# The causal convolution of the Mamba-2 branch, computed on GpSimd in place of VectorE

### What does this kernel compute?

```python
def causal_depthwise_conv(u, w, bias):          # u: (1, 512, 768), w: (4, 768)
    out = lax.conv_general_dilated(u, w[:, None, :], window_strides=(1,),
                                   padding=[(w.shape[0] - 1, 0)],
                                   dimension_numbers=('NWC', 'WIO', 'NWC'),
                                   feature_group_count=ch)
    return out + bias
...
xbc = jax.nn.silu(causal_depthwise_conv(xbc, conv_w, conv_b))
```

### What does the change do?

VectorE's item "conv" is dropped, and GpSimd computes the six groups one after the other, at the place in its program where it has prepared its first block of decay rows. A multiply-add on VectorE (`scalar_tensor_tensor`) becomes a multiply into the buffer `flat` and an addition to `stt`. GpSimd waits until the group's projection has been copied out of its bank, and until the squash of the group before has read `stt`.

```diff
@@ GpSimd
             spread(0)
+            for s in range(6):
+                pool.wait_ge(free[s % 4], turn(s % 4, ("block", 3 + s // 4)) + 1)
+                if s:
+                    pool.wait_ge(xbc_done, s)
+                step(g.tensor_scalar(stt[:, :], xbc[:, s, 0:T], hcol[:, 24 + s:25 + s], hcol[:, 48 + s:49 + s],
+                                     ALU.mult, ALU.add))
+                for j in range(1, SSM_CONV):
+                    step(g.tensor_scalar(flat[:, :], xbc[:, s, j:j + T], hcol[:, 24 + 6 * j + s:25 + 6 * j + s], None,
+                                         ALU.mult))
+                    step(g.tensor_tensor(stt[:, :], stt[:, :], flat[:, :], ALU.add),
+                         *((conv_done, s + 1) if j == SSM_CONV - 1 else ()))
             for i in range(NT):
@@ VectorE
-                elif kind == "conv":
-                    s = it[1]
-                    dve.wait_ge(masks_done, 1)
-                    dve.wait_ge(free[s % 4], turn(s % 4, ("block", 3 + s // 4)) + 1)
-                    c = stt[:, :]
-                    step(v.tensor_scalar(c, xbc[:, s, 0:T], hcol[:, 24 + s:25 + s], hcol[:, 48 + s:49 + s],
-                                         ALU.mult, ALU.add))
-                    for j in range(1, SSM_CONV):
-                        w = hcol[:, 24 + 6 * j + s:25 + 6 * j + s]
-                        ins = v.scalar_tensor_tensor(out=c, in0=xbc[:, s, j:j + T], scalar=w, in1=c,
-                                                     op0=ALU.mult, op1=ALU.add)
-                        step(ins, *((conv_done, s + 1) if j == SSM_CONV - 1 else ()))
```

### Where does the old version spend its time?

How to read it: one execution, slowest core, us unless ns; L and a number is a source line. 1 busy time by engine, 2 the same in 40 slices (tenths; PEclk the granted TensorE clock), 3 DMA queues, 4 the chain that set the end, 5 groups by cost and what they waited for, 6 DMA issues and landing times.

```text
span 917.7 us, 11182 instructions
## 1 busy us (share of the span) xinstructions
PE 843.7 (92%) x4072; PEld 668.1 (73%) x4072; DVE 574.4 (63%) x641; ACT 466.7 (51%) x543; POOL 110.1 (12%) x107
## 2 busy tenths in 40 slices
PE   2999999999999899999999998279999999989983
PEld 2667776777877678888888885168888888867762
DVE  5646438862745876324533517649899889877880
ACT  5454535463445352321322313057887888777860
POOL 5310000000000110100000100012232223222100
PEclk9999999999999899999999999679999999999996
DMA  6421112212112112222326584859999999999981
GB/s 196 145 89 50 46 60 80 92 47 92 47 46 92 38 55 92 92 92 92 96 94 217 172 302 165 309 184 322 374 371 351 376 371 364 362 372 371 370 270 24
DMA packets 85177, 169.38 MB, mean 185 GB/s; under 512 B 8761, under 2 KB 9874, under 8 KB 85138
## 3 DMA queue, kind: packets, MB, share of 16 engines
q1 hardware_dynamic: 76080, 145.89, 45.0%
q0 software_dynamic: 4896, 17.83, 7.4%
q10 hardware_dynamic: 4162, 5.13, 1.7%
HBM read 155.21 MB, written 13.63 MB: 184 GB/s over the span
## 4 chain that ended last, share of the span: by engine, by line
PE 56%; DMA 27%; DVE 9%; ACT 3%; issue 3%; SPq 0%; POOL 0%; DVEq 0%; ACTq 0%; POOLq 0%
PE bank L1763 16%; PE bank L1765 15%; PE bank L1764 15%; DMA mstage<-in_w_exp_down 10%; DMA mstage<-in_w_exp_up 9%; DMA mstage<-in_w_exp_gate 7%; PE bank L1874 1%; DVE stt L1410 1%; PE bank L1905 1%; PE bank L2084 1%; PE bank L1890 1%; ACT whi L673 1%; DVE wlo L686 1%; PE bank L1862 1%; PE bank L2006 1%
## 5 line engine op out<-in xcount | busy, mean ns | idle before, releaser
L686 DVE TENSOR_TENSOR wlo<-mstage,whi 128x2048 fp32r<-128x2048 f32 x96 | 218.6, 2291 | 42.0 <-ACT whi L673 41.3
L673 ACT ACTIVATE whi<-mstage 128x2048 fp32r<-128x2048 f32 x96 | 184.0, 1918 | 49.6 <-PE bank L1765 31.9
L686 DVE TENSOR_TENSOR wlo<-stage,whi 128x2048 fp32r<-128x2048 f32 (+1 forms) x40 | 90.8, 2273 | 107.1 <-ACT whi L673 106.6
L1763 PE MATMUL bank<-hTh,whi 128*128 128x512 f32 x368 | 149.5, 406 | 0.0
L1765 PE MATMUL bank<-hTh,wlo 128*128 128x512 f32 x368 | 144.0, 391 | 0.0
L1764 PE MATMUL bank<-hTl,whi 128*128 128x512 f32 x368 | 143.8, 391 | 0.0
L673 ACT ACTIVATE whi<-stage 128x2048 fp32r<-128x2048 f32 (+1 forms) x40 | 74.9, 1873 | 80.6 <-PE bank L1765 74.8
L1763 PE MATMUL bank<-whi,xTh 128*128 128x512 f32 x256 | 104.1, 406 | 1.9 <-DVE xTl L1705 1.8
L1765 PE MATMUL bank<-whi,xTl 128*128 128x512 f32 x256 | 101.0, 394 | 0.0
L1764 PE MATMUL bank<-wlo,xTh 128*128 128x512 f32 x256 | 100.8, 394 | 0.0
L1763 PEld LDWEIGHTS bank<-hTh,whi 128*128 128x128 f32 x368 | 69.5, 189 | 16.5 <-issue 2.8
(11 more groups left out here) (366 smaller groups left out, 1298.2 us busy)
## 6 DMA issues: line engine op xcount, KB each, us to landing
mstage<-in_w_exp_gate SPq DMA_DIRECT2D x32, 1024.0 KB, 11.7
mstage<-in_w_exp_up SPq DMA_DIRECT2D x32, 1024.0 KB, 13.9
mstage<-in_w_exp_down SPq DMA_DIRECT2D x32, 1024.0 KB, 12.3
stage<-in_w_in SPq DMA_DIRECT2D x28, 1024.0 KB, 5.0
stage<-in_w_branch SPq DMA_DIRECT2D x6, 1024.0 KB, 5.0
stage<-in_w_out SPq DMA_DIRECT2D x4, 1024.0 KB, 5.0
xin<-in_x SPq DMA_DIRECT2D x4, 512.0 KB, 5.5
x<-in_x SPq DMA_DIRECT2D x4, 512.0 KB, 7.3
```

What stands on the lines that cost most here:

```text
L673: nc.scalar.activation(whi[:, s, :, 0:n], source_of(u)[:, :, 0:n], ACT.Copy).then_inc(hi_ready, 1)
L686: nc.vector.tensor_tensor(wlo[:, s, :, 0:n], source_of(u)[:, :, 0:n], whi[:, s, :, 0:n].bitcast(F32), ALU.subtract).then_inc(lo_ready, 1)
L1763: t.matmul(out, lhs[0], rhs[0], start=start, stop=False)
```

### How fast was the old version?

| | |
|---|---|
| time, median of 3 runs | 920.07 us (917.47 to 920.16) |
| the profiled execution, its own time | 920.09 us |
| its span in the profile | 917.7 us |
| TensorE matmul busy | 843.7 us (92%) |
| VectorE busy | 574.4 us (63%) |
| ScalarE busy | 466.7 us (51%) |
| GpSimd busy | 110.1 us (12%); nothing between 100 and 240 us |
| convolution on VectorE | 6 scalings with bias of 548 ns, 18 multiply-adds of 752 ns, from 143.0 to 188.5 us |
| tanh after it on ScalarE | 6 of 633 ns, from 146.0 us |
| squash on VectorE | 6 of 690 ns, from 146.7 to 192.8 us |

### Faster or slower?

Run time went up by 2.2%.

| | changed kernel | kernel before |
|---|---|---|
| median, in the same comparison | 939.23 us (937.01 to 941.18, 4 runs) | 918.77 us (917.11 to 920.16, 4 runs) |
| the profiled execution, its own time | 937.69 us | 920.09 us |
| its span in the profile | 935.9 us | 917.7 us |
| matmul busy on TensorE | 849.6 us | 843.7 us |
| VectorE busy | 562.7 us | 574.4 us |

The ratio is 1.0223, with a 95% interval of 1.0187 to 1.0259: slower by 20 us.

A forecast was written before the change was run, and what follows sets the result against it. TensorE was taken as the bound where the change acts. GpSimd's late last groups would leave it waiting about 4 us longer: 920.1 + 4.1, or 924 us, slower; range 919 to 930.

The forecast's parts named there:

- the cost of a group: GpSimd's time for four scalings and three additions of 512 columns: about 7.8 us, 6.0 to 9.2, before contention with VectorE.
- the sum: Last two groups end near 194.5 us, 5.2 late; less 1.1 slack, TensorE waits about 4 us longer: 920.1 + 4.1.
- nothing would: After the attention, nothing takes the delay back, because TensorE and then the expert weights' transfers run without slack.
- 1.4 between them: One tanh and squash between the last two GpSimd groups, put at 1.4 us.
- the halved row: GpSimd's addition of 512 columns, put at about 0.95 us by halving the 1890 ns row for 1024 columns.
- The first four find their squash a schedule step or more away, and hide.: In the attention, GpSimd's first four groups cost no wait; only the last two come late.
- Earlier waits vanish inside that one and don't add.: TensorE's earlier waits disappear inside the one behind the last group, about 4 us later than before.
- If the two engines slow each other: Side case: VectorE and GpSimd contend, a group takes 9 to 10 us, and the kernel 927 to 929 us.
- the small waits of before: TensorE's 2.0 us in two pieces, waiting for ScalarE's exponentials; freeing VectorE gives back those and hardly more.

### Why was the prediction wrong?

The prediction was 924 us (919 to 930), slower by 4; measured were 939.2 us, slower by 20. The direction held, and so did the path: a late result of GpSimd, a tanh that stands in ScalarE's order before exponentials, and TensorE waiting for these. What failed were the cost of a group and two steps, on where TensorE would wait and how its waits add up; the clock was left out.

**The main cause.** GpSimd needs 10 to 12 us for a channel group of the convolution that VectorE finished in 2.8, and the two steps that finish a group's activation, the tanh on ScalarE and the squash on VectorE, stand at fixed places in the orders of these engines, in front of the attention's exponentials and normalisations. TensorE waited 15.9 us for these in the attention (2.0 before), and 8.0 us went to the half clock behind the waits; 13.9 + 8.0 is, to within 1 us, the 21.1 us by which the attention ended later. It was shown by moving only the places: with tanh and squash in steps 4, 6, 8, 10, 12 and 14 of the attention, and GpSimd's work as it was, the waits in the attention fell to 0.6 us and the time to 915.05 us, 0.9961 of before (0.9945 to 0.9977).

**The step that failed first: a group of four scalings and three additions was put at 7.8 us, 9.2 at the most.** Both terms were taken from rows of another shape. The addition was halved from 1890 ns, a multiply of 64 x 1024 elements, to 0.95 us, and took 1.29 us. The scaling was put at 1.0 to 1.1 us, with 1.4 as the upper bound, and took 1.56. A quiet group was 9.9 us, above the stated maximum, and the second, third and sixth, from first start to last end, took 11.8 to 11.9. That this size carries most of the result was shown by giving the scalings a second scalar (adding zero): they took 0.78 us, a quiet group 7.5 us, and the kernel 924.54 us. This total is what the sum had given for 7.8, but that is partly luck: TensorE waited 8.6 us in three places and not some 4 us in one, the attention ended 9.9 us later, and about half of it came back in later stages, where the prediction had said that nothing would.

The size alone doesn't reach the measured time. The sum put the end of the last group at 194.5 us, from a start of the fifth at 177.5, two groups of 7.8 and 1.4 between them. With 9.9 in place of 7.8 the same sum gives 928 us. The last group ended at 207.56, 13.1 us later than forecast: 6.5 because the fifth started only at 184.03, 6.2 because the last two took 21.8 us and not 15.6, and 0.3 in the gap between them. The late start of the fifth group comes from long groups too, by way of the two steps that follow.

The Trainium skill, "GPSIMD Engine Reference", section "Elementwise — side-by-side cycle accounting", has 4497 ns for an addition of 2048 float32, an estimate of 1.12 us for 512 if scaled down, nearer than the halved row. Its section "Engine selection" calls operations with one input roughly line-rate; the scaling with two scalars (0.78 us) comes nearer to the copy's 0.61 in the kernel before, the one with one scalar (1.56 us) doesn't, and the measurement decides.

**"The first four find their squash a schedule step or more away, and hide."** The first four groups were to be ready before anyone stood waiting. They weren't. TensorE waited 3.81 us behind the second group (157 us) and 1.83 behind the fourth. With the faster scalings, at 7.5 us a group, only 0.98 us of wait was left behind the second, and none behind the fourth.

**"Earlier waits vanish inside that one and don't add."** The prediction counted only the wait behind the last group. They add: the four waits of 3.8, 1.8, 2.2 and 8.1 us and the clock behind them make up the whole delay of the attention. A wait of TensorE moves the whole schedule, and with it the place of the next tanh and squash. As the next group may only start after that squash, the chain GpSimd, tanh, squash, GpSimd is stretched as well. With a second buffer for the convolved values, which lets GpSimd run ahead of the squash, the time was 931.51 us: 8 us of the 20 came from this chain, 12 remained.

**Left out: the clock.** The sum priced waits at their length. Behind three of the four waits the granted clock stood at the lower level, 1.2 GHz, for a while (0.50 to 0.51 of full speed from 158.4 to 165 us, 0.50 from 186 to 188 and from 210 to 216), and 8.0 us were lost while TensorE was busy.

**"If the two engines slow each other": a side branch that is real.** One float32 subtraction of 2048 columns on VectorE, with both inputs in SBUF, was enough to make a GpSimd instruction that started 0.27 us after it longer by 1.9 us (3.18 against 1.29). Both engines, from the timeline of the changed kernel:

```profile
149.55 2.29 DVE L686 TENSOR_TENSOR wlo<-stage,whi 128x2048 fp32r<-128x2048 f32 x1
149.82 3.18 POOL L860 TENSOR_TENSOR stt<-stt,flat 128x512 f32<-128x512 f32 x1
```

Over the six groups GpSimd was busy for 64.6 us, where its usual durations (0.82, 1.56 and 1.29 us) give 56.2. The other 8.4 us are an upper bound from the trace, not a run's result, for what sharing added to the chain. With VectorE's convolution kept and the same GpSimd work running beside it for nobody, the kernel took 926.98 us, 1.009 of before: there VectorE's multiply-adds went from 0.75 to 1.06 us in the median. The Trainium skill, "SBUF — State Buffer", section "Who interferes with whom", says that a VectorE instruction with two SBUF inputs contends with a GpSimd instruction that reads SBUF. Its section "Summary: rules for kernel authors" adds that the second one to issue is blocked until the first finishes. The trace agrees: VectorE's subtraction ended at 151.84 us and GpSimd's addition at 153.00, 1.16 us later, about the 1.29 us that it takes alone. How many microseconds of the 20 are due to sharing was not isolated. With tanh and squash moved, GpSimd was still stretched by 5.6 us (61.8 us busy against 56.2), and the kernel was faster than before: stretched instructions were not enough for a loss where the results weren't awaited at the old places.

**What held.** The VectorE time that was set free (574.4 to 562.7 us busy) brought back no more than the small waits of before, as forecast: where the late results were no longer in the way, the attention ended only 1.9 us earlier, against 2.0 us of waits in the kernel before. The whole kernel was 4 us faster there; the other 2 us appear in later stages and have no known cause.

### What carries over to other kernels?

Before work is moved to a slower engine, compare the time per result with the distance between the places where the results are consumed in the in-order engines, and move these places with it: here the same move was 20 us slower with the old places and 4 us faster with new ones (what the new places give without the move was not measured). Price an engine's operation from a row of the same form and shape, and where there is none, let the range be wide. Count a wait of TensorE at more than its length, since half-clock time may follow: here 8.0 us behind 13.9 us of added waits.

### What did the runs show of the hardware?

- On GpSimd, 128 x 512 float32 `tensor_scalar` takes 1.56 us with one scalar operand and one operation, and 0.78 us with two scalars and two operations on the same tiles. More arithmetic, half the time.
- VectorE's short scalings can be stretched as well, with GpSimd at work beside them: the normalisation of 128 x 256 probabilities took 0.36 us before, and up to 1.37 us beside a GpSimd addition that started 0.10 us earlier (173.81 us):

```profile
173.91 1.37 DVE L1397 TENSOR_SCALAR prob<-prob,rinv 128x256 f32<-128x256 f32 x1
```
